# A decoder layer on eight cores: instruction lists of their own for each engine, and the attention's mask added to the QK products by TensorE instead of multiplied in by VectorE

**Trace summary.** One profiled execution on the slowest core, in us unless ns is written; L12 is line 12 of the kernel. 1 busy time (PEld: TensorE's weight loads), 2 busy tenths in 40 slices (PEclk: granted clock), 3 DMA queues, 4 the chain that ended last, 5 costly groups with the idle time before them and its releaser, 6 DMA issues.

```text
span 1832.9 us, 25889 instructions; the slowest of 8 cores (1817.2 to 1832.9 us)
## 1 busy us (share of the span) xinstructions
PE 1555.5 (85%) x7128; PEld 657.5 (36%) x7128; DVE 1054.0 (58%) x1663; ACT 972.2 (53%) x1771; POOL 533.9 (29%) x691
## 2 busy tenths in 40 slices
PE   4978797978789987987999999989765988979798
PEld 2433332433334333333434334333222333323343
DVE  2411487557566575787675766767658665532221
ACT  1211355554666675566766776676665777532110
POOL 1133524334222435423224423232212220104110
PEclk9989998989899999989999999999887999969899
DMA  5989756786559946356896776467832465827497
GB/s 116 158 147 193 139 103 107 124 162 116 89 94 163 161 81 132 69 102 140 166 158 119 119 146 110 83 111 143 165 64 41 70 111 91 167 74 127 71 154 155
DMA packets 63354, 221.69 MB, mean 121 GB/s; under 512 B 7152, under 2 KB 7408, under 8 KB 63216
## 3 DMA queue, kind: packets, MB, share of 16 engines
q0 software_dynamic: 53712, 186.34, 61.1%
q1 hardware_dynamic: 9504, 33.70, 5.4%
HBM read 389.55 MB, written 16.78 MB: 222 GB/s over the span
## 4 chain that ended last, share of the span: by engine, by line
PE 52%; DVE 15%; ACT 13%; issue 10%; DMA 6%; POOL 3%; DVEq 1%; ACTq 0%; SPq 0%; POOLq 0%
PE pp L575 11%; PE pp L547 11%; PE pp L559 10%; PE pp L717 5%; ACT maskb L878 4%; PE pp L628 2%; PE pp L734 2%; PE pp L747 2%; DMA fw<-ffn_up 2%; DVE sc L1146 2%; PE pp L707 2%; DMA xs<-x 2%; ACT R L869 2%; PE pp L696 2%; PE pp L674 2%
## 5 line engine op out<-in xcount | busy, mean ns | idle before, releaser
L547 PE MATMUL pp<-hT,fw 128*128 128x512 bf16 x1408 | 360.0, 395 | 45.9 <-DMA fw<-ffn_up 16.6
L559 PE MATMUL pp<-hT,fw 128*128 128x512 bf16 x1408 | 354.5, 390 | 16.3 <-ACT th L787 11.2
L575 PE MATMUL pp<-gT,fw 128*128 128x512 bf16 x1408 | 334.0, 390 | 22.7 <-DVE gT L1004 12.0
L869 ACT ACTIVATE R<-pp,wabs 128x512 f32<-128x512 f32 (+3 forms) x320 | 183.7, 620 | 146.7 <-PE pp L675 67.6
L1146 DVE SCALAR_TENSOR_TENSOR sc<-R,wsgn,sc 128x512 f32<-128x512 f32 (+3 forms) x280 | 208.6, 751 | 64.3 <-ACT R L869 45.2
L878 ACT ACTIVATE maskb<-sc,sm 128x384 bf16<-128x384 f32 (+13 forms) x154 | 201.2, 1306 | 41.9 <-DVE sm L1186 40.2
L547 PEld LDWEIGHTS pp<-hT,fw 128*128 128x128 bf16 x1408 | 135.2, 100 | 221.1 <-issue 82.9
L1271 POOL DMA_DIRECT2D fw<-ffn_up x176 | 98.4, 560 | 391.9 <-PE pp L559 360.4
L575 PEld LDWEIGHTS pp<-gT,fw 128*128 128x128 bf16 x1408 | 135.9, 100 | 195.9 <-issue 51.8
L559 PEld LDWEIGHTS pp<-hT,fw 128*128 128x128 bf16 x1408 | 136.6, 100 | 189.7 <-issue 47.0
L1207 DVE TENSOR_TENSOR E<-E,mT 128x1024 bf16<-128x1024 bf16 x136 | 99.8, 737 | 155.1 <-ACT E L897 154.8
(11 more groups left out here) (169 smaller groups left out, 2099.6 us busy)
## 6 DMA issues: line engine op xcount, KB each, us to landing
fw<-ffn_up POOLq DMA_DIRECT2D x176, 512.0 KB, 6.7
fw<-ffn_down POOLq DMA_DIRECT2D x88, 512.0 KB, 7.2
mw<-mix_w POOLq DMA_DIRECT2D x64, 384.0 KB, 6.2
mw<-mix_w POOLq DMA_DIRECT2D x40, 512.0 KB, 6.8
xs<-x SPq DMA_DIRECT2D x32, 512.0 KB, 8.7
x<-xs SPq DMA_DIRECT2D x16, 512.0 KB, 7.1
out<-xs SPq DMA_DIRECT2D x16, 512.0 KB, 4.7
mw<-mix_w POOLq DMA_DIRECT2D x4, 400.0 KB, 5.8
```

The source lines that it names most:

```text
L547: mm = e.matmul(bank(b), lhsT=wv[:, c, :], rhs=hT[:, c, :], start=c == 0, stop=c == 7)
L559: mm = e.matmul(bank(b), lhsT=wv[:, c, :], rhs=hT[:, c, :], start=c == 0, stop=c == 7)
L575: mm = e.matmul(bank(b), lhsT=fslot[i % FW_SLOTS][:, q % 16 * 128:q % 16 * 128 + 128], rhs=gT[:, f, :], start=f == 0, stop=f == 21)
L869: e.activation(out=Rr[r % 3][:, 0:n], in_=bank(b, n), func=AF.Relu, scale=wabs[:, t, 2 * j + hp:2 * j + hp + 1]).then_inc(a_s, 1)
```

**Old kernel.**

| | us |
|---|---|
| median of 3 runs | 1843.59 |
| lowest, highest | 1840.94, 1845.57 |
| the profiled execution | 1835.58 |
| its span (slowest core) | 1832.9 |

**Task.**

```python
D_MODEL = 1024
BATCH = 8
SEQ = 2048
N_HEADS = 8
HEAD_DIM = 64
TOPK_MAX = 256
D_FF = 2816
...
def swiglu(h, w1, w3, w2):
    return (jax.nn.silu(h @ w1) * (h @ w3)) @ w2
...
        dots = jnp.einsum('bqhd,bsd->bqhs', qib, ki).astype(jnp.float32)
        score = jnp.einsum('bqhs,bqh->bqs', jax.nn.relu(dots), wib.astype(jnp.float32)) * idx_scale
        score = jnp.where(causal[None], score, -jnp.inf)
        _, sel = lax.top_k(score, topk)
        valid = sel <= qpos[None, :, None]
        ks = gather(k, sel)
        vs = gather(v, sel)
        logits = jnp.einsum('bqhd,bqkd->bqhk', qb, ks).astype(jnp.float32) * scale
        logits = jnp.where(valid[:, :, None, :], logits, -jnp.inf)
        p = jax.nn.softmax(logits, axis=-1).astype(v.dtype)
        return jnp.einsum('bqhk,bqkd->bqhd', p, vs)
...
        x = x + 0.5 * swiglu(rms_norm(x, ffn1_norm[l]), ffn1_w1[l], ffn1_w3[l], ffn1_w2[l])
        h = rms_norm(x, mix_norm[l])
        z = h @ w_in[l]
...
        merged = (jax.nn.sigmoid(g_attn) * (y_attn @ proj_attn[l])
                  + jax.nn.sigmoid(g_pool) * (y_pool @ proj_pool[l]))
        x = x + merged @ w_out[l]
        x = x + 0.5 * swiglu(rms_norm(x, ffn2_norm[l]), ffn2_w1[l], ffn2_w3[l], ffn2_w2[l])
```

**Patch.** Two things are changed. First, `make_plan` gives a list for each engine. It still picks PE's next step by rank and lateness, but the parts of a step that lie on ACT, DVE and POOL are put into a pending set of their engine when the part before them ends, and each engine takes from its set what can start first, so an engine's order need not be PE's; a step of the scores is now two pairs of ACT and DVE parts. The rough costs, the dependencies and the assumed landing times of the loads are set anew, and weight loads are placed after the reading that frees their slot. Second, DVE writes the mask as 0 or -1e30 (`is_lt` times `NEG`) rather than 1 or 0, and after the two QK matmuls of a key block PE adds two of the identity times the transposed mask, 512 columns each, to the same two banks. The product on DVE and its semaphore are gone: PV waits for the exponentials.

```diff
-    free = {"pe": 0.0, "act": 0.0, "dve": 0.0, "pool": 0.0}
-    bank_free = {b: 0.0 for b in RING + (6, 7)}
-    attending = set()
-    order = []
     MM = 0.22
...
-                yield need, ("sc", no), [("pe", 0.1 + MM * us), ("act", 0.36 + 0.9 * us), ("dve", 0.36 + 1.1 * us)], ((2, RING), 1)
+                yield need, ("sc", no), [("pe", 0.1 + MM * us)] + [("act", 0.14 + 0.4 * us), ("dve", 0.16 + 0.55 * us)] * 2, ((2, RING), 1)
...
-                yield need, ("qk", e), [("pe", 0.08 + MM), ("act", 1.15), ("dve", 0.75)], ((2, RING), 1)
+                yield need, ("qk", e), [("pe", 0.1 + 3 * MM), ("act", 1.0)], ((2, RING), 1)
...
-                need = [("qk", e)] + ([("o banks",)] if jj == 0 else []) + ([("fin", t - 1)] if t and jj == 0 else [])
-                yield need, ("pv", e), [("pe", 2 * MM)], None
+                need = [("qk", e)] + ([("fin", t - 1)] if t and jj == 0 else [])
+                yield need, ("pv", e), [("pe", 2 * MM)], ((2, (6, 7)), None) if jj == 0 else None
...
+    engines = ("pe", "act", "dve", "pool", "sp")
+    free = {e: 0.0 for e in engines}
+    order = {e: [] for e in engines}
+    pending = {e: [] for e in engines}
+    FOREVER = 1.0e9
+    bank_free = {b: 0.0 for b in RING + (6, 7)}
+    attending = set()
+    silu = {}
     table, since = "silu", 0.0
-    silu = {}
-    makers = [scores, mix_q, search, mix_in, ffn_norm, merge, attend_qk, attend_pv, mask_turn, mix_pool, ffn]
-    threads = [[make(), None] for make in makers]
-    for th in threads:
-        th[1] = next(th[0])
     tile_end = []
-    total = 0
     for t in range(NT):
-        total += len(score_units(t))
-        tile_end.append(total - 1)
-    while any(th[1] for th in threads):
+        tile_end.append((tile_end[-1] if t else -1) + len(score_units(t)))
+    count = 0
+
+    def hop(k):
+        return done[k] + 0.15
+
+    def finish(what, when):
+
+        done[what] = when
+        if what[0] == "sc" and what[1] in tile_end:
+            done["tile", tile_end.index(what[1])] = when
+        if what[0] == "fin" and len(what) == 2:
+            attending.discard(what[1])
+            bank_free[6] = bank_free[7] = when + 0.15
+        if what[0] == "lw":
+            done[what] = when + (7.0 if what[1] >= FW_SLOTS else 14.0)
+        if what[0] == "lm":
+            done[what] = when + 7.5
+        if what[0] in ("xl", "xb"):
+            done[what] = when + 14.0
+
+    def issue(op, when):
+
+        eng, cost = op["parts"][op["at"]]
+        key = (op["thread"], eng, op["what"][0] == "u1")
+        serial = issued[key] = issued.get(key, 0) + 1
+        pending[eng].append({"ready": when, "cost": cost, "op": op, "at": op["at"], "serial": (key, serial)})
+
+    issued, passed = {}, {}
+
+    def wants(p):
+
+        op, ready = p["op"], p["ready"]
+        what = op["what"]
+        key, serial = p["serial"]
+        if passed.get(key, 0) != serial - 1:
+            return None
+        if p["eng"] == "act" and what[0] == "u1" and what[1] >= 2:
+            if ("u3", what[1] - 2, 1) not in done:
+                return None
+            ready = max(ready, hop(("u3", what[1] - 2, 1)))
+        other = {"u3": "u1", "pa": "ga", "pp": "gp"}.get(what[0])
+        if p["eng"] == "dve" and other:
+            first = (other, what[1], 1) if other == "u1" else (other, what[1])
+            if first not in done:
+                return None
+            ready = max(ready, hop(first))
+        if p["eng"] == "act" and what[0] == "sc":
+            r = 2 * what[1] + (p["at"] > 1)
+            if r >= 3:
+                if ("r", r - 3) not in done:
+                    return None
+                ready = max(ready, hop(("r", r - 3)))
+        return ready
...
+        choice = None
+        for eng in engines[1:]:
+            best = None
+            for p in pending[eng]:
+                p["eng"] = eng
+                ready = wants(p)
+                if ready is None:
+                    continue
+                at = max(ready, free[eng])
+                bonus = BONUS.get(p["op"]["what"][0], 0.0)
+                if best is None or (at, ready - bonus) < best[0]:
+                    best = ((at, ready - bonus), p)
+            if best and (choice is None or best[0][0] < choice[0]):
+                choice = (best[0][0], eng, best[1])
...
+        if best and (choice is None or best[2] <= choice[0]):
+            _, n, at, b = best
+            th = threads[n]
+            need, what, parts, banks = th["head"]
+            th["head"] = next(th["steps"], None)
+            if what[0] == "qk":
+                attending.add(next(t for t in range(NT) if what[1] < keys_before(t + 1)))
+            step = what + (b if banks and banks[1] is not None else ())
+            order["pe"].append(step)
+            count += 1
+            end = at + parts[0][1]
+            free["pe"] = end
+            end += 0.16
+            done[("pe",) + what] = end
             for z in b:
-                bank_free[z] += SLACK
-        done[what] = when
-        if what[0] == "fin" and len(what) == 2:
-
-            attending.discard(what[1])
-            bank_free[6] = bank_free[7] = when
-        if what[0] == "lw":
-            done[what] = when + (8.0 if what[1] >= FW_SLOTS else 16.0)
-        if what[0] == "lm":
-            done[what] = when + 10.0
-        if what[0] == "sc" and what[1] in tile_end:
-            done["tile", tile_end.index(what[1])] = when
-        if what[0] in ("xl", "xb"):
-            done[what] = max(now, when) + 16.0
-        order.append(what + b)
-        th[1] = next(th[0], None)
...
+        at, eng, p = choice
+        pending[eng].remove(p)
+        passed[p["serial"][0]] = p["serial"][1]
+        op, i, cost = p["op"], p["at"], p["cost"]
+        what, parts, step = op["what"], list(op["parts"]), op["step"]
+        if eng == "act" and what[0] in ("qk", "u1"):
+            if what[0] == "u1":
+
+                silu[what[1]] = table == "silu" or at - since > 6.0
+                if not silu[what[1]]:
+                    parts.append(("dve", 0.6))
+                elif table == "exp":
+                    cost += 1.3
+                    table = "silu"
+            else:
+                if table == "silu":
+                    cost += 1.3
+                table, since = "exp", at
+        end = at + cost
+        free[eng] = end
+        order[eng].append(step + ((i - 1) // 2,) if what[0] == "sc" else step)
+        count += 1
+        if what[0] == "sc":
+            if eng == "act":
+                bank_free[op["banks"][i // 2]] = end + 0.15 + SLACK
+                op["at"] = i + 1
+                issue(op, end + 0.15)
+            else:
+                done["r", 2 * what[1] + (i > 2)] = end
+                if i == 4:
+                    finish(what, end)
+            continue
+        if op["spec"] and op["spec"][1] == i:
+            for z in op["banks"]:
+                bank_free[z] = end + 0.15 + SLACK
+        if i + 1 < len(parts):
+            op["parts"], op["at"] = parts, i + 1
+            issue(op, end + 0.15)
+        else:
+            finish(what, end)
+            if what[0] == "d" and what[2] % 2:
+                order["sp"].append(step)
+                done["st"] = 0.0
+                done["st", what[1], what[2]] = end + 6.0
...
-            for step in PLAN:
+            for step in PLAN["pe"]:
...
                         e.wait_ge(a_qT, t + 1)
+                        e.wait_ge(a_mT, MASKS_TO[t])
                     take(b0)
                     take(b1)
-                    e.matmul(bank(b0), lhsT=kT2[0:64, jj * 128:(jj + 1) * 128], rhs=qTr[0:64, t % Q_RING, :, :], start=True, stop=True)
-                    e.matmul(bank(b1), lhsT=kT2[64:128, jj * 128:(jj + 1) * 128], rhs=qTr[64:128, t % Q_RING, :, :], start=True, stop=True).then_inc(p_qk, 1)
+                    hidden = mT[:, jj * 128:(jj + 1) * 128].unsqueeze(1).to_broadcast([128, 4, 128])
+                    e.matmul(bank(b0), lhsT=kT2[0:64, jj * 128:(jj + 1) * 128], rhs=qTr[0:64, t % Q_RING, :, :], start=True, stop=False)
+                    e.matmul(bank(b1), lhsT=kT2[64:128, jj * 128:(jj + 1) * 128], rhs=qTr[64:128, t % Q_RING, :, :], start=True, stop=False)
+                    e.matmul(bank(b0), lhsT=ident, rhs=hidden, start=False, stop=True)
+                    e.matmul(bank(b1), lhsT=ident, rhs=hidden, start=False, stop=True).then_inc(p_qk, 1)
                     busy[b0] = busy[b1] = (a_e, no + 1)
                 elif kind == "pv":
                     no = step[1]
                     t, jj = KEYS[no]
-                    e.wait_ge(v_pt, no + 1)
+                    e.wait_ge(a_e, no + 1)
...
-            for step in PLAN:
+            for step in PLAN["act"]:
...
-                    no, b0, b1 = step[1:]
+                    no, hp = step[1], step[4]
                     t, j, s0, n = UNITS[no]
+                    r = 2 * no + hp
                     e.wait_ge(p_s, no + 1)
```

(96 more changed lines are left out.)

110 lines of the change are left out of this document (60 added, 50 removed).

**Predicted.** The prediction took TensorE (PE) to bound the kernel, busy 1555.5 of 1832.9 us. Its sum was 1843.6 + 35 (mask) - 60 (lists) = about 1819 us; it predicted 1820 us, range 1774 to 1868.

**Outcome.** The kernel now needs 1.0% less time.

The changed kernel takes 0.9895 of the time of the kernel before, with a 95% interval of 0.9858 to 0.9932. It took 1822.2 and 1823.2 us, against 1838.1 to 1845.6 before: about 19 us less.

A forecast was written before the change was run, and what follows sets the result against it.

The forecast's parts named there:

- That PE bounds the kernel, and the mask on PE costs time: PE busy 1555.5 of 1832.9 us; 272 mask matmuls add about 65 us, less 16 for a wait, 15 in gaps: +35.
- The forecast's other side: Whole kernel: lists give back only 20 us, all mask matmuls lie on PE's path; about 1865 us; slower had chance 0.35.
- That own lists take 60 us out of PE's gaps: Of PE's 277 us of gaps, separate engine lists remove an estimated 60 us beyond what the mask fills.
- a stage lifted to the mean: The stretch at 1300 to 1400 us, PE busy 63.4%, raised to the other stretches' mean of 86%, gives 20 us.
- That steadier work raises the clock: PE's granted clock, 0.81 at 1300 to 1400 us, should rise with steadier work; no separate size given.
- +35 and -60: Whole kernel: mask on PE costs 35 us net, lists take out 60 us of PE's gaps.

**Why the prediction was right, and where its terms were not.**

**The outcome.** The forecast was 1820 us, faster by 1.3%; the measured ratio is 0.9895, about 1823 us. The main cause of the gain is that ACT, DVE and POOL have instruction lists of their own, made with the planner's new costs, landing times and dependencies: with these alone and the mask left on DVE the kernel took 1811 us against 1841 before, a ratio of 0.9827. The mask's move to PE is no part of the gain. Alone, in the old plan, it cost 1.0% (1861 us), and on top of the new lists about 0.7%.

**That PE bounds the kernel, and the mask on PE costs time: right in sign, too large.** The prediction gave the move +65 us of PE work, less 16 us for the wait it ends and 15 us that fall into gaps: +35 us net. Measured net costs were 19 us with the old plan and 12 us with the new lists. Both sides of that sum were off. The 272 matmuls in place cost 38 us, not 50: with them left out the changed kernel took 1785 us instead of 1823. They made PE busy for 51 us (1580.9 - 1529.9, 0.19 us each) and not 65, and its gaps fell by 13 us, from 254 to 241, close to the 15 of the forecast. And the product on DVE was worth some 26 us, not 16: that is the distance from the kernel with no mask applied, 1785 us, to the one with the product on DVE, 1811 us, though the two also have different plans. So the 16.1 us that PE was seen to wait for the masked `E` were probably too little for what taking the product away gives; that its 99.8 us of DVE time also held up the scores and the search would explain it, but was not shown. The forecast's other side, about 1865 us, is by its own terms 1843.6 + 65 - 16 - 20 = 1873 us.

How the new matmuls stand in the changed kernel's timeline, in a stretch at full clock (start us, us, engine, line):

```profile
1557.92 0.39 PE L811 MATMUL pp<-qT,kT 64*128 64x512 bf16 x1
1557.92 0.39 PE L812 MATMUL pp<-qT,kT 64*128 64x512 bf16 x1
1558.24 0.39 PE L813 MATMUL pp<-mT,ident 128*128 128x512 bf16 x1
1558.47 0.38 PE L814 MATMUL pp<-mT,ident 128*128 128x512 bf16 x1
1558.68 0.59 PE L824 MATMUL pp<-E,vaug 128*128 128x512 bf16 x2
```

The two QK products of 64 rows start together and PE is through them in 0.32 us, but each mask matmul has 128 rows and takes its own place, 0.23 and 0.21 us: masking a key block takes PE longer (0.44 us) than its QK products. The Trainium skill, "TensorE: Matmul & The Clock Gate", section "Wait — 56ns, not 53.3ns?", gives 215.7 ns from start to start for 512 columns at 2.4 GHz; the trace's 0.21 us for the second mask matmul agrees, and the first took 0.23 us. By that page an estimate for all 272 would be 59 us.

**That own lists take 60 us out of PE's gaps: half as large in time, and not by way of the gaps.** The prediction let the lists fill gaps in which ready work stood behind work that wasn't. Together with the new figures and dependencies they gave 30 us. They are needed for it: new figures and dependencies in one common list took 1838 us (ratio 0.9969, no measurable change), and PE's new list with the other engines put back into one order, no entry moved by more than 8 places, took 1938 us. The figures count as well: own lists planned with the old durations and landing times took 1828 us, half of the gain. The prediction spoke of the order alone and did not name this second part. That the new figures are nearer to the chip is not shown: in one list the planner's own clock ended at 1732 us with them, where the measured span was 1837 us, and with the old ones at 1740 us against 1833.

The sum of PE's gaps did not fall. With own lists and the mask on DVE it was 1816.5 - 1532.1 = 284 us in the profiled execution, where it was 277 us before (on the six cores whose matmul records are whole in both, 273 to 284 against 266 to 280). The gaps moved: from 172 to 140 us in the first 1200 us and from 56 to 47 us after 1400 us, but from 49 to 97 us between. What fell is PE's busy time for the same 7128 matmuls, from 1555.5 to 1532.1 us. These two profiled executions are only 16 us apart, where the medians differ by 30. The changed kernel has 241 us of gaps because the mask's matmuls fill 13 us of them and because the product on DVE is gone.

**Where the rest of the expected gain went.** The step that failed is the one that took the weak stretch at 1300 to 1400 us, PE busy 63% at clock 0.81, as the place where the lists would give most ("a stage lifted to the mean"). There it got worse. From 1200 to 1400 us PE was busy 151 us before and 120 us after, at a mean clock of 0.89 and 0.76; with lists of their own and the mask on DVE 103 us at 0.68, and with the old plan and the mask on PE 170 us at 0.92. So the hole belongs to the new plan, and it has two parts. With one list for all engines and the new figures and dependencies PE was already down to 134 us at 0.78. The gain was made elsewhere: in the first 1200 us PE was busy 1076 us instead of 1028 (1060 with the mask left on DVE, where the total work is the same as before), and after 1400 us its gaps fell from 56 to 37 us (1821.6 - 1400 less 384.2 busy, against 1832.9 - 1400 less 376.7). From the end of a block at 1226 us on (1302 before), PE had no feed-forward work at all in the hole: the new plan had used up the blocks that were ready, and the next one depends on the merge of the third chunk. That merge started at 1330 us instead of 1260, although the attention that it needs had finished at 1135 us instead of 1258. The plan makes it wait for the transposed queries of the fourth chunk's last tile, and in PE's list 32 score steps stand between the projections of the last but one tile and that transpose (14 before). There PE waits for the scores' relus: 57.3 us from 1200 to 1400 us, 15.0 before (the first line: us in total, times, longest us; L787 is the score product). Right behind the transpose (L757) the first gate of the merge (L834) starts:

```profile
PE pp L787 <- ACT R L985: 57.3, 31, 4.3
...
1327.17 0.61 PE L757 MATMUL pp<-ident,scr 128*128 128x128 bf16 x4
...
1330.18 3.20 PE L834 MATMUL pp<-hTc,mw 128*128 128x512 bf16 x8
```

The merge is as late (1328 to 1348 us) in all four kernels that have a mask and a plan with the new dependencies, also in the one with one list for all engines (1337 us), and not in the old plan with the mask on PE (1276 us). So the late merge comes with the new dependencies or the placing of the loads, and own lists deepen the hole by finishing the block before it earlier. The planner saw it coming: by its own clock the first gate ends at 1273 us, in the old plan at 1169. Which dependency it is was not tested; a plan with the merge ahead of the projections wasn't run, since both use the same scratch.

**That steadier work raises the clock: right, and it is where the gain shows.** The granted clock in the stretch from 200 to 400 us rose from 0.91 to 0.95, and over the span from 0.934 to 0.944, and 1408 equal feed-forward matmuls were busy 350.9 instead of 360.0 us. That is why PE is only 25 us busier with 272 matmuls more: without these it was busy 1529.9 us instead of 1555.5 for equal work. With own lists and the mask on DVE the mean clock over the span stayed at 0.933, but it was 0.98 instead of 0.95 in the first 1200 us, where most of the work is done, and low in the hole, where there is little. In the hole the same thing works against the kernel, with 0.76 instead of 0.89. The two levels of this clock are 1.2 and 2.4 GHz, so a mean of 0.76 means, as an estimate, that near half of that stretch was at the lower one.

**The sum.** It came out within 3 us because two terms that were about three times and twice too large, +35 and -60, have opposite signs: the measured ones are +12 and -30, which add up to -18, and the measured change is -19. The direction of both terms was earned; the closeness was luck.

**What to carry to other kernels.**

A work item moved from a half-idle engine to the busiest one is a loss until shown otherwise: here 272 matmuls cost 38 us in place, and 100 us of DVE time gave back about 26, so the change as a whole was 12 us slower than its better half alone. Where many threads of work are interleaved by a plan made ahead of time, give every engine its own order and try the durations that the plan assumes: new figures in one list brought nothing, own lists with the old figures half. Read the sum of the gaps and the busy time apart: here a faster kernel had as many us of gaps as before, and less busy time for the same matmuls. And look ahead from what a denser stretch uses up: filler work that is spent early is missing later, and the stretch that was weakest before can become weaker.

**What the runs showed of the hardware.**

Small changes of order are dear: entries moved by at most 8 places on ACT, DVE and POOL, with the same instructions and the same PE order, took 115 us more (1938 against 1823 us). The same accumulation on DVE (280 of them, 196 with 128x512 float32, the others narrower) took 751 ns in the mean before and 694 ns after, and the 128x512 ones by themselves 846 and 751 ns:

```profile
L1261 DVE SCALAR_TENSOR_TENSOR sc<-R,wsgn,sc 128x512 f32<-128x512 f32 (+3 forms) x280 | 190.9, 694 | 36.5 <-ACT R L985 20.5
```

It was 756 ns in the old plan with the mask moved alone, and 679 to 695 ns in all five other variants, whose plans have the new dependencies: with and without the mask on DVE, with own lists and with one order. So it goes with the plan and not with the mask; what slows it in the old one was not tested.
